# Rests of the second head pair's and the loop's weights on VectorE in the stick-breaking mixer

**Profiler page.** One profiled execution on the slowest core, in us unless ns is written; L12 is line 12 of the kernel. 1 busy time (PEld: TensorE's weight loads), 2 busy tenths in 40 slices (PEclk: granted clock), 3 DMA queues, 4 the chain that ended last, 5 costly groups with the idle time before them and its releaser, 6 DMA issues.

```text
span 1940.2 us, 36874 instructions
## 1 busy us (share of the span) xinstructions
PE 1816.2 (94%) x14492; PEld 1781.9 (92%) x14492; DVE 1180.7 (61%) x1724; ACT 960.5 (50%) x1088; POOL 525.2 (27%) x409
## 2 busy tenths in 40 slices
PE   7999989969999999997998999989899998979999
PEld 7999879969999899996998999978899997879998
DVE  6655678866555565555666655564477764337776
ACT  5443667755344754443335434564455454445544
POOL 2000556630004500044564000565400036550001
PEclk9999989989999999998999999999999998889999
DMA  6555323225554445533343555433245443344542
GB/s 222 201 192 217 112 89 113 103 97 189 179 188 175 152 174 176 192 129 110 106 151 109 197 178 190 158 131 131 88 182 185 179 157 109 109 152 152 195 179 102
DMA packets 45165, 298.21 MB, mean 154 GB/s; under 512 B 5024, under 2 KB 5408, under 8 KB 15920
## 3 DMA queue, kind: packets, MB, share of 16 engines
q1 hardware_dynamic: 45104, 297.38, 43.1%
HBM read 296.31 MB, written 1.05 MB: 153 GB/s over the span
## 4 chain that ended last, share of the span: by engine, by line
PE 68%; issue 9%; DVE 9%; POOL 7%; ACT 5%; DMA 1%; SPq 0%; POOLq 0%; ACTq 0%; DVEq 0%
PE wk L362 13%; PE wk L364 13%; PE wk L363 13%; PE acc L362 8%; PE acc L364 8%; PE acc L363 8%; POOL w_lo L2277 7%; DVE sumsq L595 1%; ACT w_hi L314 1%; DVE x_lo L439 1%; DVE x L404 1%; PE wk L372 1%; PE wk L374 1%; PE wk L373 1%; ACT tmp L544 1%
## 5 line engine op out<-in xcount | busy, mean ns | idle before, releaser
L2277 POOL TENSOR_TENSOR w_lo<-raw,w_hi 128x512 fp32r<-128x512 f32 (+2 forms) x403 | 524.5, 1333 | 1399.9 <-ACT w_hi L314 1399.6
L314 ACT ACTIVATE w_hi<-raw 128x2048 fp32r<-128x2048 f32 (+5 forms) x300 | 532.6, 1783 | 460.1 <-PE wk L364 373.1
L363 PE MATMUL wk<-x_lo,w_hi 128*128 128x256 f32 x2560 | 730.6, 285 | 0.0
L362 PE MATMUL wk<-x_hi,w_hi 128*128 128x256 f32 x2208 | 636.4, 288 | 23.0 <-DVE x_lo L439 11.7
L364 PE MATMUL wk<-x_hi,w_lo 128*128 128x256 f32 x2208 | 630.8, 286 | 0.0
L334 DVE TENSOR_TENSOR w_lo<-raw,w_hi 128x2048 fp32r<-128x2048 f32 x180 | 411.8, 2290 | 162.3 <-ACT w_hi L314 162.3
L363 PEld LDWEIGHTS wk<-x_lo,w_hi 128*128 128x128 f32 x2560 | 495.6, 194 | 0.5
L362 PEld LDWEIGHTS wk<-x_hi,w_hi 128*128 128x128 f32 x2208 | 429.3, 194 | 27.0 <-DVE x_lo L439 12.4
L364 PEld LDWEIGHTS wk<-x_hi,w_lo 128*128 128x128 f32 x2208 | 429.0, 194 | 0.0
L362 PE MATMUL acc<-h_hi,w_hi 128*128 128x256 f32 x1376 | 393.9, 286 | 33.9 <-DVE h_lo L2191 10.8
L363 PE MATMUL acc<-h_lo,w_hi 128*128 128x256 f32 x1376 | 389.3, 283 | 0.0
(11 more groups left out here) (297 smaller groups left out, 2244.4 us busy)
## 6 DMA issues: line engine op xcount, KB each, us to landing
raw<-w_ffn_loop SPq DMA_DIRECT2D x120, 1024.0 KB, 4.8
raw<-w_conv_loop SPq DMA_DIRECT2D x60, 1024.0 KB, 4.8
raw<-w_mla_loop SPq DMA_DIRECT2D x18, 768.0 KB, 4.2
raw<-w_hgrn_loop SPq DMA_DIRECT2D x12, 896.0 KB, 4.5
raw<-w_ple_gate SPq DMA_DIRECT2D x8, 1024.0 KB, 4.8
raw<-w_odd_loop SPq DMA_DIRECT2D x10, 768.0 KB, 4.3
raw<-w_even_loop SPq DMA_DIRECT2D x6, 1024.0 KB, 4.8
raw<-w_odd_proj SPq DMA_DIRECT2D x6, 1024.0 KB, 4.8
```

Source lines behind the costliest of these rows:

```text
L314: nc.scalar.activation(w_hi[slot][:, 0:n], raw[slot][:, 0:n], ACT.Copy).then_inc(S("hi_ready"), 1)
L362: nc.tensor.matmul(dst, hi, a_hi, start=start, stop=False, skip_group_check=True)
L363: nc.tensor.matmul(dst, hi, a_lo, start=False, stop=False, skip_group_check=True)
L2277: last = nc.gpsimd.tensor_tensor(w_lo[slot][:, a:b], raw[slot][:, a:b], w_hi[slot][:, a:b].bitcast(F32), ALU.subtract)
```

**Timings so far.**

| | before |
|---|---|
| median of three runs | 1941.15 us |
| the profiled execution, its span | 1942.22 us, 1940.2 us |
| busy share: TensorE, VectorE, ScalarE, GpSimd | 94%, 61%, 50%, 27% |
| rest of one 128x2048 unit on GpSimd (four pieces) | 5.0 to 5.5 us |
| TensorE's waits within the mixer, 1296 to 1386 us | `h_lo` L1901 2.7 us; the first keys L1855 2.4 us; L1893 1.0 us; the mask L1876 1.0 us (0.8 us of it in the third body) |
| the mask L1876 in the four bodies | 0.95, 0.95, 1.54, 1.40 us |
| VectorE idle ahead of L1891, in the first three bodies | 3.4, 3.5, 3.5 us |

**Computes.**

```python
def stick_breaking_attention(q, k, v):
    ...
        z = jnp.einsum('bhqd,bhkd->bhqk', q_blk, kh) * scale
        visible = key_pos[None, :] < q_pos[:, None]
        log_fail = jnp.where(visible, jax.nn.log_sigmoid(-z), 0.0)
        cum_rev = lax.cumsum(log_fail, axis=3, reverse=True)
        ...
        weights = jnp.where(visible, jnp.exp(jax.nn.log_sigmoid(z) + later), 0.0)
        return jnp.einsum('bhqk,bhkd->bhqd', weights, vh)

def even_mixer(h, w_in, q_gain, k_gain, pool_w, pool_scale, w_out):
    q, k, v, xb = jnp.split(h @ w_in, [SB_WIDTH, 2 * SB_WIDTH, 3 * SB_WIDTH], axis=-1)
    q = rms_norm(q.reshape(b, s, SB_HEADS, SB_HEAD_DIM), q_gain)
    k = rms_norm(k.reshape(b, s, SB_HEADS, SB_HEAD_DIM), k_gain)
    o_a = stick_breaking_attention(q, k, v)
    o_b = multiscale_pool(xb, pool_w, pool_scale)
    return jnp.concatenate([o_a, o_b], axis=-1) @ w_out
```

**Change tried.** VectorE makes the rests of `even.proj1` and `even.loop`, eight units in all. In body i it makes that of unit 1 of pair i+1 behind `stick` (and `lo`), that of unit 2 behind `normed`, and that of unit 0 of pair i+2 behind `pool`; unit 0 of the second pair's is made ahead of the loop, behind `dve_final`. GpSimd skips both segments. The list `rests_on_dve_too` is empty.

```diff
--- before.py
+++ after.py
@@ -325,6 +325,8 @@
                 round_unit(act, seg, i + 1, k + SLOTS - seg.per)
 
         rests_on_dve = [ph[1] + ".loop" for ph in phases if ph[0] in ("ffn", "conv")]
+        rests_on_dve_too = []
+        rests_on_dve += ["even.proj1", "even.loop"]
 
         def dve_rest(v, seg, i, k):
 
@@ -1905,22 +1907,33 @@
             values(0)
             if behind_final("even"):
                 dve_final(v)
+            def rest(i, k):
+                if 1 <= i < SB_PAIRS:
+                    seg, at = proj_place("even", i)
+                    if k < seg.per:
+                        dve_rest(v, seg, at, k)
+
+            rest(1, 0)
             for i in range(SB_PAIRS):
-                if i + 1 == SB_PAIRS:
+                has_next = i + 1 < SB_PAIRS
+                if not has_next:
                     lo(i - 1)
                 stick(i)
-                if i and i + 1 < SB_PAIRS:
+                if i and has_next:
                     lo(i - 1)
-                if i + 1 < SB_PAIRS:
+                rest(i + 1, 1)
+                if has_next:
                     qk(i + 1)
                 weights_arg(i)
                 masked(i)
-                if i + 1 < SB_PAIRS:
+                if has_next:
                     normed(i + 1)
+                rest(i + 1, 2)
                 out(i)
-                if i + 1 < SB_PAIRS:
+                if has_next:
                     values(i + 1)
                 pool(i)
+                rest(i + 2, 0)
             lo(SB_PAIRS - 1)
             return dve_add_acc(v, "even", 1.0, mixer_segs("even")[4])
 
@@ -2279,7 +2292,8 @@
                     last.then_inc(S(f"lo_ready{slot}"), 1)
                 if s.n == 1:
                     for k in range(s.per):
-                        rest(0, k)
+                        if (s.name, k) not in rests_on_dve_too:
+                            rest(0, k)
                 else:
                     with g.Fori(0, s.n) as i:
                         for k in range(s.per):
```

**Outcome.** The kernel now needs 0.52% more time.

| | before | with the change |
|---|---|---|
| median time, 18 executions each | 1941.78 us | 1951.97 us |
| ratio, with 95% interval | | 1.0052 (1.0031 to 1.0072) |
| the profiled execution, its span | 1942.22 us, 1940.2 us | 1947.9 us, 1946.1 us |
| mixer stretch of the profiled execution | 88.67 us | 98.87 us |
| TensorE's waits for a rest of VectorE in the mixer | none | 8.6 us, three times |

The account below looks back on a forecast made before the run. The prediction took TensorE to bound the stage, with the places of the rests in VectorE's order deciding the cost. Its terms, 5.5 + 1.7 + 1.1 + 1.7 = 10.0 us, gave 1951.2 us, range 1946 to 1955.

Parts of the forecast that it names:

- Taking eight rests from GpSimd removes nothing from TensorE's path: Mixer: none of TensorE's waits is for GpSimd's rests, which stand ready long before use, so moving them gains nothing.
- A new wait of 5.5 us for the first rest: Second pair's first unit: its rest stands behind eight final-norm multiplies on VectorE, so TensorE newly waits 5.5 us.
- Half speed behind it, 1.7 us: Behind the first new wait: TensorE restarts at half speed, adding 1.7 us.
- The row that the forecast leaned on, 0.59 over 4.2 us: Profile row read as the granted clock behind the mixer's end, from which the loss of about 1.7 us was taken.
- 1.1 us in the second body: Second body: the first unit's rest behind the pool multiply is ready at 1324.1, where TensorE began at 1322.94: 1.1 us.
- 1.7 us in the third body: Third body: 2.0 us wait for the first unit's rest, partly absorbed by the 0.8 us mask wait, plus delayed mean.
- The 0.5 us that the forecast put on a mean delayed by the rest ahead of the scaling: Third body: a rest ahead of the next query and key scaling delays the mean by some 0.5 us.
- The third unit's rests cost nothing: Third unit's rests fall into VectorE idle time of about 3.4 us; later loads still land before ScalarE rounds them.

**Why the prediction was right, and where its terms were off.**

**The main cause.** The kernel became 10.2 us slower, 1951.97 against 1941.78 us, because TensorE, which was busy nearly all the time there, now waits for rests that GpSimd used to have ready early. By far the largest part is one rest: that of the second head pair's first unit, which VectorE makes behind eight final-norm multiplies of 3.22 us. TensorE sat idle 5.57 us for it. With that one rest alone on VectorE and the other seven on GpSimd, the kernel took 1947.38 us against 1940.42 us, and the mixer took 6.74 us more, where the whole change adds 10.20. It is the place and not the amount of work. The five rests of each segment's second and third unit (units 1 and 2) cost the mixer 6.02 us where the change puts them. With those of unit 1 moved to where VectorE had been idle, the mixer of the profiled execution took 0.59 us less than before; the times of that kernel spread too far, 1938 to 1967 us, to show it.

**"Taking eight rests from GpSimd removes nothing from TensorE's path"** held for the rests themselves, and missed 0.6 us beside them. No wait of TensorE in the mixer before was for a rest of GpSimd. But the 0.59 us that the five well placed rests gained in the third body are the mask of the stick: TensorE had waited 0.80 us for it and waited 0.21 us once it took 0.95 us in place of 1.54. In the kernel before, GpSimd went on subtracting for another 0.7 us after this mask had begun, and the mask took 0.6 us more than 0.95 us. In the last body GpSimd went on for 0.6 us, and the mask took 0.45 us more. In the first two bodies they overlapped by 0.04 us at most, and the mask took 0.95 us. The Trainium skill ("SBUF — State Buffer", section "SBUF: two separate sides") says that GpSimd and a VectorE operation with two SBUF inputs lock one another out of a shared port pair for a whole instruction. These four durations agree with it.

**"A new wait of 5.5 us for the first rest"** held: 5.57 us.

**"Half speed behind it, 1.7 us"** was right in kind and too large. The clock was 0.50, but only until 2.7 us behind the wait, because it had fallen already within the wait (0.64 over it); 2.7 us at half clock lose 1.35 us. Body 1 grew by 6.39 us where 5.5 + 1.7 = 7.2 were forecast; 0.2 us of the difference are an old wait for the mask that the new wait took in. The row that the forecast leaned on, 0.59 over 4.2 us, is not behind the mixer's end but in its closing tiles, behind a wait of 2.13 us, and the same kernel ran at 1.00 behind a wait of 2.36 us just ahead of the first body. So that row could not give the size. The Trainium skill ("Perfetto Trace Analysis", section "Matmul Optimizations") advises to issue matmuls back to back in batches, since the engine scales its power by its use. The change agrees, with 0.50 behind the waits of 5.57 and 2.01 us and 1.00 behind the wait of 1.03 us.

**"1.1 us in the second body"**: a wait of 1.03 us, a growth of 1.30 us.

**"1.7 us in the third body"** is the term that came out too small: 2.37 us. The wait was the forecast one, 2.01 us. The forecast put the clock behind it at nothing, without a reason; the clock fell to 0.50 for 3.3 us, and the unit's products took 7.5 us (1351.20 to 1358.66) instead of 6.0. With the 0.8 us of the old wait for the mask taken off, 2.0 + 1.5 - 0.8 = 2.7 us; 0.2 of the 0.3 us that this is too much lie in shorter gaps before and behind the mean. The 0.5 us that the forecast put on a mean delayed by the rest ahead of the scaling did not arise: TensorE was later than the scaling, which itself waited 0.62 us for it. Both belong together. In two other kernels the clock stayed at 1.00 behind the same rest, and the body went as forecast: with the first rest moved ahead TensorE waited 2.01 us for the rest and 0.46 us for the mean and the body grew by 1.60 us, and with matmuls of zeros in the wait it waited 0.51 us for the mean and the body grew by 1.61 us. So the term was sized for a clock that does not fall, and the fall added 0.77 us to it. Whether it falls is not the wait's length alone; what decides it stays open.

**"The third unit's rests cost nothing"** held: with them on VectorE in their places, and unit 1's moved, no body grew by more than 0.01 us. No rest on VectorE in the mixer waited for ScalarE's rounding.

**What the forecast had nearly overlooked** is the rest of unit 1 ahead of the scaling of queries and keys. It called this harmless in the first body and 0.5 us in the third. In the change that is so, but only because the late unit 0 hides it. With the unit 1 rests given back to GpSimd nothing came back (mixer 10.53 us over before against 10.20). With the first rest moved to idle time and the rest left in place, TensorE waited 1.44 us for the mean in the first body instead, so that this body still grew by 1.70 us.

So the forecast of 10.0 us met 10.2 us partly by luck, by two errors that cancel: 0.8 us too much in the first body and 0.9 us too little in the next two.

**What to carry to other kernels.**

A piece of work moved to another in-order engine must be placed by two questions: who waits for it, and who waits for what now stands behind it. An engine that is 61% busy can still have no free place at a given point; the idle gaps that its timeline names, with their releasers, are the places. Here three of five rests moved into such gaps turned a loss of 6 us in the mixer into none, as far as one profiled execution shows. When a move costs, give back one unit at a time and also put one in alone: two delays into the same engine hide one another, so what comes back when one is removed does not tell what it costs by itself.

**What the runs showed of the hardware that was not expected.**

- A wait of 2.01 us in a stage of nearly full work was followed by a clock of 0.50, one microsecond after work had begun again (0.97 from 1351.20 to 1352.20, 0.50 from 1352.20 to 1355.50). With the first rest moved ahead the same wait of 2.01 us was not (1.00 over 7.8 us behind it). A wait of 2.36 us ahead of the first body went either way too: 1.00 behind it in the kernel before, 0.50 where the first rest alone was moved to VectorE. No wait of 1.02 to 1.04 us for a rest or for the mean was followed by a fall.
- Matmuls of zeros that filled the first wait without a gap still ran in part at the lower level (0.77 over 5.6 us). The clock had fallen before the first of them, behind a stretch in which TensorE had been idle for 2.4 us, and 24 of 512 columns took 6.63 us.
- The same rest took 2.63 us on VectorE while GpSimd made another beside it (the first rest alone on VectorE), and 2.29 us while GpSimd was idle. GpSimd's own, a whole unit, took 7.01 us there and 5.05 us in the kernel before.
